# A hybrid decoder layer on eight cores: 64 rows on every core, or 128 rows on four, with GpSimd gathering the weights

## The chip, the cores and the metric

The kernel runs on the 8 cores of one Trainium2 chip. A core has TensorE (matrix products into PSUM, 8 banks of 128 x 512 f32), VectorE, ScalarE, GpSimd and SyncE, its own SBUF and 16 DMA engines. Cores 0 to 3 are one die, 4 to 7 the other; cores 2w and 2w+1 are a pair. Each core is given its own copy of all weights in HBM. The metric is the device time in microseconds of the slowest core. Engines wait for each other on semaphores; a DMA adds 16 to its semaphore when it has landed.

## The reference

One layer, all in f32, D = 2048, 512 tokens, one sequence:

```
n = rms_norm(x, g_mix);  z = n @ w_in                       # 2048 x 8704
q, k, v, B, C, h, gate_a, gate_c = split(z)                 # 1024,256,256,1024,1024,1024,2048,2048
q, k = partial_rope(q), partial_rope(k)
y_attn = sliding_window_attention(q, k, v, sinks) @ w_attn_o   # 16 heads of 64, 4 kv heads, window 128
y_conv = (B * causal_conv3(C * h)) @ w_conv_o
h1 = x + (sigmoid(gate_a) * y_attn + sigmoid(gate_c) * y_conv) @ w_out
h2 = h1 + cross_attention(rms_norm(h1, g_x), rms_norm(mem, g_mem)) # 4 heads of 128, 256 memory tokens
h3 = h2 + (silu(g) * u) @ w_down,   g, u = rms_norm(h2, g_ffn) @ w_gate_up   # width 5632
out = rms_norm(h3, g_final)
```

## The kernel before, in words

**Tiling.** Each of the 8 cores computes 64 tokens (T = 64) and the 128 tokens ahead of them as halo, for keys, values and the convolution's last two rows. The 64 rows are held folded: partitions 0 to 63 have the left half of the columns, 64 to 127 the right half. Hence a weight product has a stationary operand of 128 x 64 (64 tokens, one tile of 128 rows of D) and is made twice, once for each half of the columns, into PSUM partitions 0 to 63 and 64 to 127; the two use different columns of TensorE's array. A product in f32 shows as two records in the trace.

**Weights.** All weights are laid out as 248 slots of [128, 2048] f32 (1 MiB). SyncE (L326) issues them in order into a ring of 16 slots in SBUF; slot n waits (L332) until slot n - 16 is used, and the last matmul of a slot adds to its `slot_used` semaphore. The order of slots is the order of TensorE's program: queries, keys and values, conv C and h, conv B, the two gates, memory keys and values, conv and attention output projections, w_out, cross queries, cross output, gate/up in six groups, down. Helpers: `narrow` (L402), `wide` (L377), `wide_by_columns` (L389).

**The halo and the memory.** The halo's normalised rows are transposed on TensorE and multiplied by the same slots: L440 for keys and values (128*128, 512 columns), L460 for the last 32 rows of conv C and h, as 32-column tiles. The memory tokens' keys and values (L570) are made by three fp32r products with operands split into a high and a low part by ScalarE and VectorE.

**Small steps.** Products and rows are turned by TensorE transposes against an identity (L367, L613 and others); ScalarE and VectorE evacuate PSUM (L730, L909, L1052). The squares of a row's two halves are summed by a one-column product (L358, L719). VectorE and ScalarE are in order, each with its own list. At the end h3 is squared, normalised, and stored by SyncE and ScalarE. GpSimd has no work of its own.

Of the kernel before, what the change touches and what calls it, by code (L numbers as in the profile page):

```python
# [7 lines left out]
F32 = mybir.dt.float32  # L27
F32R = mybir.dt.float32r
# [4 lines left out]
NCORES = 8  # L33
P = 128
D = 2048
SEQ = 512
T = SEQ // NCORES
HALO = 128
# [6 lines left out]
QH = NQ // 2  # L45
# [7 lines left out]
XHD = 128  # L53
XW = XH * XHD
FF = -(-8 * D // (3 * 256)) * 256
FT = FF // P
GROUP = 1024
GROUPS = -(-FF // GROUP)
EPS = 1e-6
NEG = -1.0e30  # L60
BANK = 512
KEYS = 2 * HALO
CONSTS = P + KEYS + 2 * ROT + 1


SLOT = 2048
RING = 16
S_Q = 0
S_KV = S_Q + D * NQ * HD // (P * SLOT)
S_CONV = S_KV + D * 2 * NKV * HD // (P * SLOT)  # L70
S_CB = S_CONV + 2 * D * CONV // (P * SLOT)
S_GA = S_CB + D * CONV // (P * SLOT)
S_GC = S_GA + KT
S_MEM = S_GC + KT
S_CONVO = S_MEM + D * 2 * XW // (P * SLOT)
S_ATTNO = S_CONVO + CT
S_OUT = S_ATTNO + CT
S_XQ = S_OUT + KT
S_XO = S_XQ + XH
S_FFN = S_XO + XH  # L80
S_DOWN = S_FFN + 2 * D * FF // (P * SLOT)
SLOTS = S_DOWN + FT
SPLITS = 4

LAST_PIECES = ((0, BANK), (BANK, BANK + BANK // 2), (BANK + BANK // 2, 2 * BANK))


def group_width(i):
    return min(GROUP, FF - GROUP * i)


def group_slots(i):

    return D * group_width(i) // (P * SLOT)


def gate_slot(i):
    return S_FFN + sum(2 * group_slots(j) for j in range(i))


def natural(k):

    return KT // 2 * (k % 2) + k // 2


def build_program():
    nc = bass.Bass("TRN2", target_bir_lowering=False)

    def given(name, shape):
        return nc.dram_tensor(name, shape, F32, kind="ExternalInput").ap()  # L110

    x_own_d = given("x_own", [P, D // 2])
    x_halo_d = given("x_halo", [HALO, D])
    mem_d = given("mem_rows", [MT, P, D])
    consts_d = given("consts", [P, CONSTS])
    params_d = given("params", [P, 4 * KT + QH + TAPS * CT])
    g_final_d = given("g_final_halves", [2, D // 2 + P])
    weights_d = given("weights", [SLOTS, P, SLOT])
    out_d = nc.dram_tensor("out_folded", [P, D // 2], F32, kind="ExternalOutput").ap()

    with ExitStack() as ctx:
# [9 lines left out]
        def put(name, shape):  # L131

            offset = used_bytes[0]
            used_bytes[0] += -(-int(np.prod(shape[1:])) * 4 // 32) * 32
            return at(name, offset, shape)

        def over(name, other, extra, shape, dtype=F32):

            return at(name, places[other] + extra, shape, dtype)
# [4 lines left out]

        ring = put("ring", [P, RING, SLOT])
        x_halo = put("x_halo", [P, D])
        halo_junk = put("halo_junk", [P, D])
        mem_rows = [over("mem_rows0", "x_halo", 0, [P, D]), over("mem_rows1", "halo_junk", 0, [P, D])]
        vx = over("vx", "x_halo", 0, [P, MT, XW])
        hid_t = over("hid_t", "x_halo", 0, [P, FT, T])  # L150
        halo_t = put("halo_t", [P, KT, HALO])
        w_lo = over("w_lo", "halo_t", 0, [P, SPLITS, XW], F32R)
        probs = over("probs", "halo_t", 0, [P, QH, KEYS])
        silu = over("silu", "halo_t", 0, [P, 2, BANK])
        hid = over("hid", "halo_t", 4 * KB, [P, 2, BANK])
        h = put("h", [P, D // 2])
        x_t = put("x_t", [P, KT, T])
        g_final = put("g_final", [P, D // 2])
        kx = over("kx", "g_final", 0, [P, XH, NMEM])
        sg_attn = put("sg_attn", [P, D // 2])  # L160
        y = over("y", "sg_attn", 0, [P, D // 2])
        sg_conv = put("sg_conv", [P, D // 2])
        junk = over("junk", "sg_conv", 0, [P, D // 2])
        k_own = put("k_own", [P, NKV, 2, HD])
        k_halo = put("k_halo", [P, NKV, 2, HD])
        v_own = put("v_own", [P, NKV, HD])
        v_halo = put("v_halo", [P, NKV, HD])
        q = put("q", [P, QH, HD])
        w_hi = over("w_hi", "q", 0, [P, SPLITS, XW], F32R)
        q_t = put("q_t", [P, QH // 2, 2, T])  # L170
        k_t = put("k_t", [P, NKV, KEYS])
        probs_t = put("probs_t", [P, 2, QH, 2, T])
        merged_t = over("merged_t", "probs_t", 0, [P, KT, T])
        mem_hi = over("mem_hi", "probs_t", 0, [P, 2, NMEM], F32R)
        mem_lo = over("mem_lo", "probs_t", 2 * KB, [P, 2, NMEM], F32R)
        kx_rows = over("kx_rows", "probs_t", 4 * KB, [P, MT, XW])
        attn_t = over("attn_t", "k_halo", 0, [P, CT, T])
        cc = put("cc", [P, BANK])
        conv_v = put("conv_v", [P, BANK])
        cb = put("cb", [P, BANK])  # L180
        conv_halo = put("conv_halo", [P, BANK])
        v_t = put("v_t", [P, CT, TAPS - 1 + T])
        conv_tmp = over("conv_tmp", "cc", 0, [P, CT, T])
        conv_t = over("conv_t", "conv_v", 0, [P, CT, T])
        g_halves = over("g_halves", "cc", 0, [2, D // 2 + P])
        xq = over("xq", "cc", 0, [P, 2, XHD])
        xq_t = over("xq_t", "cc", KB, [P, 2, 2, T])
        xp = over("xp", "conv_v", 0, [P, 2, NMEM])
        xp_t = over("xp_t", "cb", 0, [P, 2, MT, 2, T])
        xo_t = over("xo_t", "conv_halo", 0, [P, XH, T])  # L190
        consts = put("consts_s", [P, CONSTS])
        params = put("params_s", [P, 4 * KT + QH + TAPS * CT])
        rope_tmp = over("rope_tmp", "v_t", 0, [P, 4, QH, HALF])
        halo_c = put("halo_c", [P, 4, 2, TAPS - 1])
        pairs = put("pairs", [P, P])
        stats = put("stats", [P, 64])
# [6 lines left out]
        sinks = params[:, 4 * KT:4 * KT + QH]  # L203
        conv_w = [params[:, 4 * KT + QH + CT * i:4 * KT + QH + CT * i + CT] for i in range(TAPS)]

        taken = [0]

        def stat(n):
            taken[0] += n
            return stats[:, taken[0] - n:taken[0]]  # L210

        sq = [stat(2) for _ in range(4)]
        var = [stat(1) for _ in range(7)]
        rms = [stat(1) for _ in range(7)]
        newton = stat(1)
        soft = put("soft", [P, 5, QH])
        row_max, neg_max, row_sum, sink_exp, inv_sum = (soft[:, i, :] for i in range(5))
        xsoft = put("xsoft", [P, 4, 2])
        sq_mem = put("sq_mem", [P, MT, 2])
        q_scale, table_warm = stat(1), stat(1)  # L220
        assert base + used_bytes[0] <= nc.sbuf_usable_end, (base + used_bytes[0], nc.sbuf_usable_end)

        bank = [ctx.enter_context(nc.psum_tensor(f"bank{i}", [P, BANK], F32)) for i in range(8)]

# [5 lines left out]
        s_mem = [sem(f"mem_loaded{i}") for i in range(MT)]  # L230
# [5 lines left out]
        s_pairs = sem("pairs_ready")  # L236
        s_pads = sem("pads_cleared")
        s_sq = [sem(f"{n}_squares_ready") for n in ("x", "h1", "h2", "h3")]
        s_halo_sq = sem("halo_squares_ready")
        s_mem_sq = sem("mem_squares_ready")  # L240
        s_pair = sem("squares_paired")
# [5 lines left out]
        s_halo_n = sem("halo_normalised")  # L247
        s_haloT = sem("halo_transposed")
        s_halo_t = sem("halo_t_ready")
        s_q_out = sem("q_copied")  # L250
        s_kv_out = sem("own_kv_copied")
        s_kvh_out = sem("halo_kv_copied")
        s_rope = sem("q_then_k_turned")
        s_qkT = sem("q_then_k_transposed")
        s_qk_t = sem("q_t_then_k_t_ready")
        s_mem_n = sem("mem_normalised")
        s_memT = sem("mem_transposed")
        s_mem_t = sem("mem_parts_ready")
        s_w_hi = sem("weights_hi_ready")
        s_w_lo = sem("weights_lo_ready")  # L260
        s_w_parts = sem("weights_parts_used")
        s_kx_rows = sem("xkey_rows_copied")
        s_kxT = sem("xkeys_transposed")
        s_cc_out = sem("conv_c_copied")
        s_ch_out = sem("conv_halo_copied")
        s_v = sem("conv_v_ready")
        s_cb_out = sem("conv_b_copied")
        s_vT = sem("conv_v_transposed")
        s_v_t = sem("v_t_ready")
        s_chT = sem("conv_halo_transposed")  # L270
        s_ch_c = sem("conv_halo_h_copied")
        s_cbT = sem("conv_b_transposed")
        s_conv_t = sem("conv_t_ready")
# [4 lines left out]
        s_probsT = sem("probs_transposed")  # L278
        s_probs_t = sem("probs_t_ready")
        s_sga = sem("attention_gate_ready")  # L280
        s_sgc = sem("conv_gate_ready")
        s_heads = sem("heads_done")
        s_attn_t = sem("attn_t_ready")
        s_merged = sem("merged_ready")
        s_mergedT = sem("merged_transposed")
        s_merged_t = sem("merged_t_ready")
        s_kx = sem("xkeys_copied")
        s_h = sem("residual_halves_added")
        s_xq_out = sem("xq_copied")
        s_xqT = sem("xq_transposed")  # L290
        s_xq_t = sem("xq_t_ready")
# [5 lines left out]
        s_xp_t = sem("xprobs_t_ready")  # L297
        s_vx = sem("xvalues_copied")
        s_xheads = sem("xheads_done")
        s_xo_t = sem("xo_t_ready")  # L300
# [917 lines left out]
```

## Time and profile before

| | |
|---|---|
| median of 3 runs | 801.72 us (800.06 to 803.8) |
| the profiled execution, slowest core | span 799.0 us |
| spans of the 8 cores in it | 793.7 to 799.0 us |
| TensorE busy | 573.6 us (72%) |
| VectorE, ScalarE, GpSimd busy | 88.6, 69.9, 0.2 us |
| DMA | 264.96 MB, mean 332 GB/s |
| weight slots | 247 of 1024 KB, and one in three pieces |

The span runs from a core's first instruction to its last; the profiled execution has no other time of its own, and the runs were timed apart from it. A line of instructions has the place in the code, the engine, the operation, the written and read tensors, and a count. Matmuls are pipelined, so a record's own length overlaps the next one's: what a product costs in a stream is read from the distance between starts. "128*64 128x512" is a stationary operand of 128 rows and 64 columns and a moving one of 128 x 512. PEld is the load of the stationary operand, which lies beside products. PEclk is the granted share of TensorE's 2.4 GHz.

### The profile page before, as it was taken

What the parts mean: (1) busy time and instruction counts of PE and PEld (TensorE: products, weight loads), DVE (VectorE), ACT (ScalarE), POOL (GpSimd) and SP (SyncE); (2) the same over time, 40 slices, a digit from 0 to 9 for tenths busy, and PEclk for the clock granted to TensorE, in tenths of its full rate; (3) what the DMA queues carried; (4) which work ended last, traced back from release to release, by engine and by line L of the source; (5) the groups of instructions that cost most, each with busy time, mean ns of one, the idle gap of its engine ahead of it and who ended that gap; (6) DMA issues with size and microseconds to landing.
All of it is one profiled execution on the core that took longest, in us unless ns stands there. A gap on an engine that the chain in (4) does not pass through costs nothing.

```text
span 799.0 us, 6911 instructions; the slowest of 8 cores (793.7 to 799.0 us)
## 1 busy us (share of the span) xinstructions
PE 573.6 (72%) x2662; PEld 224.5 (28%) x2662; DVE 88.6 (11%) x195; ACT 69.9 (9%) x134; POOL 0.2 (0%) x4
## 2 busy tenths in 40 slices
PE   4798897667679999765986656666566667656665
PEld 1242232123138734223421212112112232112112
DVE  1203002102027711011100000000000000000001
ACT  2003010202024401002100000000000000000000
POOL 0000000000000000000000000000000000000000
PEclk9999999999999999998899999999999999999998
DMA  8999999999999999999999999999999999999992
GB/s 260 345 342 340 328 346 340 341 341 336 345 340 337 342 338 341 343 342 338 334 346 345 334 333 344 341 343 334 339 341 343 337 325 348 341 343 333 339 336 101
DMA packets 37571, 264.96 MB, mean 332 GB/s; under 512 B 4258, under 2 KB 4898, under 8 KB 5540
## 3 DMA queue, kind: packets, MB, share of 16 engines
q1 hardware_dynamic: 37104, 264.00, 97.2%
q10 hardware_dynamic: 436, 0.53, 0.3%
q8 instruction: 22, 0.36, 0.2%
q14 instruction: 9, 0.07, 0.0%
HBM read 263.99 MB, written 0.52 MB: 331 GB/s over the span
## 4 chain that ended last, share of the span: by engine, by line
SPq 73%; DMA 13%; PE 10%; issue 2%; DVE 1%; ACT 1%; DVEq 0%; ACTq 0%
SPq L339 72%; DMA ring<-weights 13%; PE bank L570 5%; PE bank L377 2%; PE bank L389 1%; SPq L346 1%; PE bank L647 0%; PE bank L553 0%; SPq L332 0%; PE bank L402 0%; PE bank L536 0%; PE bank L711 0%; ACT L854 0%; PE bank L641 0%; PE bank L634 0%
## 5 line engine op out<-in xcount | busy, mean ns | idle before, releaser
L402 PE MATMUL bank<-ring,x_t 128*64 128x512 f32 (+1 forms) x960 | 209.7, 562 | 106.5 <-DMA ring<-weights 102.8
L402 PEld LDWEIGHTS bank<-ring,x_t 128*64 128x64 f32 x960 | 70.3, 137 | 237.8 <-issue 234.6
L377 PE MATMUL bank<-ring,hid_t 128*64 128x512 f32 x344 | 86.2, 621 | 44.8 <-DMA ring<-weights 44.7
L377 PE MATMUL bank<-ring,x_t 128*64 128x512 f32 x256 | 61.6, 601 | 32.6 <-DMA ring<-weights 32.5
L377 PEld LDWEIGHTS bank<-ring,hid_t 128*64 128x64 f32 x344 | 25.4, 139 | 104.8 <-issue 104.8
L377 PEld LDWEIGHTS bank<-ring,x_t 128*64 128x64 f32 x256 | 18.4, 136 | 74.4 <-issue 74.4
L454 PE MATMUL bank<-ring,x_t 128*64 128x512 f32 x128 | 29.2, 597 | 5.0 <-DMA ring<-weights 5.0
L377 PE MATMUL bank<-ring,merged_t 128*64 128x512 f32 x112 | 26.0, 598 | 8.6 <-DMA ring<-weights 8.1
L570 PE MATMUL bank<-w_hi,mem_hi 128*128 128x512 f32 x64 | 27.1, 424 | 1.7 <-DVE w_lo L1031 1.7
L570 PE MATMUL bank<-w_lo,mem_hi 128*128 128x512 f32 x64 | 25.7, 401 | 0.0
L570 PE MATMUL bank<-w_hi,mem_lo 128*128 128x512 f32 x64 | 25.7, 401 | 0.0
L874 ACT ACTIVATE silu<-bank,stats 128x512 f32<-128x512 f32 (+1 forms) x6 | 3.9, 651 | 230.4 <-PE bank L402 230.4
L730 ACT ACTIVATE w_hi<-ring 128x512 fp32r<-128x512 f32 x32 | 19.9, 633 | 26.2 <-PE bank L570 26.2
L1031 DVE TENSOR_TENSOR w_lo<-ring,w_hi 128x512 fp32r<-128x512 f32 x32 | 20.5, 683 | 0.0
L1092 DVE SCALAR_TENSOR_TENSOR hid<-bank,stats,silu 128x512 f32<-128x512 f32 (+1 forms) x6 | 4.2, 706 | 137.6 <-PE bank L402 137.6
L1083 DVE COPY hid_t<-bank 128x512 f32<-128x512 f32 (+1 forms) x6 | 3.9, 647 | 122.8 <-PE bank L662 122.8
L454 PEld LDWEIGHTS bank<-ring,x_t 128*64 128x64 f32 x128 | 9.7, 136 | 24.5 <-issue 24.5
L460 PE MATMUL bank<-ring,halo_t 128*32 128x512 f32 x128 | 15.4, 598 | 0.0
L377 PEld LDWEIGHTS bank<-ring,merged_t 128*64 128x64 f32 x112 | 8.3, 136 | 25.0 <-issue 25.0
L440 PE MATMUL bank<-ring,halo_t 128*128 128x512 f32 x32 | 14.8, 605 | 0.0
L1104 DVE TENSOR_TENSOR g_final<-bank,g_final 128x512 f32<-128x512 f32 x2 | 1.4, 691 | 121.0 <-ACT junk L745 121.0
L745 ACT ACTIVATE junk<-bank 128x512 f32<-128x512 f32 x2 | 1.2, 597 | 147.0 <-PE bank L711 147.0
(186 smaller groups left out, 297.7 us busy)
## 6 DMA issues: line engine op xcount, KB each, us to landing
ring<-weights SPq DMA_DIRECT2D x247, 1024.0 KB, 33.6
mem_rows<-mem_rows SPq DMA_DIRECT2D x2, 1024.0 KB, 33.1
x_halo<-x_halo SPq DMA_DIRECT2D x1, 1024.0 KB, 12.4
h<-x_own SPq DMA_DIRECT2D x1, 512.0 KB, 6.2
ring<-weights SPq DMA_DIRECT2D x1, 512.0 KB, 32.3
ring<-weights SPq DMA_DIRECT2D x2, 256.0 KB, 27.5
out_folded<-y SPq DMA_DIRECT2D x1, 256.0 KB, 2.1
out_folded<-y ACTq DMA_DIRECT2D x1, 256.0 KB, 2.3
```

Of the source, the lines that this page charges most:

```text
L339: sp.dma_start(slot(n), weights_d[n]).then_inc(s_loaded[n % RING], 16)
L346: sp.dma_start(mem_rows[mt][:, :], mem_d[mt]).then_inc(s_mem[mt], 16)
L377: mm = nc.tensor.matmul(banks[c][half * T:half * T + T, :], left, slot(n)[:, col:col + BANK], start=first, stop=last)
L389: mm = nc.tensor.matmul(banks[c][half * T:half * T + T, :], left(k), slot(n + k)[:, col:col + BANK], start=k == first, stop=k == last)
L402: mm = nc.tensor.matmul(bk[half * T:half * T + T, 0:width], left(k), slot(n)[:, col:col + width], start=k == 0, stop=k == KT - 1)
L440: mm = nc.tensor.matmul(bank[6][:, :], halo_t[:, k, :], slot(n)[:, BANK * i:BANK * i + BANK], start=k == 0, stop=k == KT - 1)
L454: nc.tensor.matmul(bk[half * T:half * T + T, :], row(k), slot(m)[:, col:col + BANK], start=k == 0, stop=k == KT - 1)
L460: mm = nc.tensor.matmul(bank[3][32 * part:32 * part + 32, :], halo_t[:, k, HALO - 32:HALO], slot(m)[:, col:col + BANK], start=k == 0, stop ...
L570: mm = nc.tensor.matmul(xkv_bank[c][mt][:, :], rows, w[:, j % SPLITS, :], start=k == 0 and i == 0, stop=k == KT - 1 and i == 2)
L730: return nc.scalar.activation(out, src, ACT.Copy, scale=scale)
L1031: low = nc.vector.tensor_tensor(w_lo[:, j % SPLITS, :], slot(S_MEM + k // 2)[:, col:col + XW], w_hi[:, j % SPLITS, :], ALU.subtract)
L1092: nc.vector.scalar_tensor_tensor(hid[:, i % 2, 0:w], bank[(7, 6)[i % 2]][:, 0:w], rms[5], silu[:, i % 2, 0:w], ALU.mult, ALU.mult).then_in ...
```

## The change

The program is rewritten. Core 2w works on 128 tokens (T = 128), rows 128w to 128w + 127; core 2w + 1 runs the same program, and only the output of the even cores is used. Rows are no longer folded. A slot now holds four tiles of 128 rows by one block of 512 columns, and one product takes each with a stationary operand of 128 x 128:

```diff
-            def narrow(n, tiles, width, left, bk):
-                pe.wait_ge(*loaded(n))
-                for i, k in enumerate(tiles):
-                    for half in range(2):
-                        col = 2 * width * i + half * width
-                        mm = nc.tensor.matmul(bk[half * T:half * T + T, 0:width], left(k), slot(n)[:, col:col + width],
-                                              start=k == 0, stop=k == KT - 1)
-                mm.then_inc(s_used[n % RING], 1)
+            def slot_products(n, ks, left, bk, first, last):
+                pe.wait_ge(*loaded(n))
+                for i, k in enumerate(ks):
+                    mm = nc.tensor.matmul(bk[:, :], left(k), slot(n)[:, quarter(i)], start=k == first, stop=k == last)
+                mm.then_inc(s_used[n % RING], 1)
+            def column_block(n, tiles, left, bk):
+                for s in range(tiles // PIECES):
+                    slot_products(n + s, range(PIECES * s, PIECES * s + PIECES), left, bk, 0, tiles - 1)
```

The weights, again 248 slots of 1 MiB, come by indirect DMAs that GpSimd issues into a ring of 12. The table `places` has, for each slot, 128 row numbers; on an odd core every number is out of bounds, so that the gather moves nothing. The ring is cleared first, six slots each by VectorE and ScalarE.

```diff
+        @block.gpsimd
+        def _(pool):
+            pool.wait_ge(s_places, 16)
+            bound = pool.to_reg(SLOTS * P - 1)
+            for n in range(SLOTS):
+                if n >= RING:
+                    pool.wait_ge(*used(n - RING))
+                else:
+                    pool.wait_ge(s_zero[n % 2], n // 2 + 1)
+                pool.indirect_dma_start(
+                    out=slot(n), out_offset=None, in_=weights_d,
+                    in_offset=bass.IndirectOffsetOnAxis(ap=places_s[:, n:n + 1], axis=0),
+                    bounds_check=bound, oob_is_err=False).then_inc(s_loaded[n % RING], 16)
...
+            for n in range(1, RING, 2):
+                nc.scalar.memzero(slot(n)).then_inc(s_zero[1], 1)
...
+            for n in range(0, RING, 2):
+                nc.vector.memset(slot(n), 0.0).then_inc(s_zero[0], 1)
...
+    table = np.arange(SLOTS * P, dtype=np.uint32).reshape(SLOTS, P).T
+    work, idle = np.ascontiguousarray(table), np.full((P, SLOTS), SLOTS * P, np.uint32)
```

SyncE keeps x, the halo and the memory, which come transposed from HBM (`x_halo_t`, `mem_t`), so their TensorE transposes go. The halo's and the memory's squares are made by ScalarE and summed by products with ones; the memory's norm is applied to the finished keys and values. The fp32r splits go: memory keys and values are plain f32 products, two tiles of 128 memory tokens against each slot.

```diff
+            def memory_products(n, s, banks):
+                pe.wait_ge(*loaded(n))
+                for mt in range(MT):
+                    for i in range(4):
+                        k = 4 * s + i
+                        mm = nc.tensor.matmul(banks[mt][:, :], mem_t[:, k, mt * P:mt * P + P], slot(n)[:, quarter(i)],
+                                              start=k == 0, stop=k == KT - 1)
+                mm.then_inc(s_used[n % RING], 1)
...
+            pe.wait_ge(s_memt, 1)
+            for s in range(KS):
+                memory_products(S_XK + s, s, bank[0:2])
+                if s == 1:
+                    h_transposed(1, 3)
+            pe.wait_ge(s_h, 3)
+            for s in range(KS):
+                pe.wait_ge(s_xt, 4 + s + 1)
+                slot_products(S_XQ + s, range(4 * s, 4 * s + 4), row, bank[2], 0, KT - 1)
```

Attention is made in two waves of eight heads with the gate products between them; w_out, cross output and down go by four column blocks of 512 each, gate and up by eleven blocks of 512. Each result of four tiles is turned by four transposes. The memory values come after the cross queries, with the cross scores between their slots. The last norm's squares are taken per column block, and the result is written as two halves of 1024 columns, one by VectorE and SyncE, one by ScalarE.

## Rows read from the trace of the kernel before

**Rows 1.** The page's head, and its part 1: busy us, share, instructions.

```profile
span 799.0 us, 6911 instructions; the slowest of 8 cores (793.7 to 799.0 us)
PE 573.6 (72%) x2662; PEld 224.5 (28%) x2662; DVE 88.6 (11%) x195; ACT 69.9 (9%) x134; POOL 0.2 (0%) x4
```

**Rows 2.** The chain that ended last, by engine: shares of the span.

```profile
SPq 73%; DMA 13%; PE 10%; issue 2%; DVE 1%; ACT 1%; DVEq 0%; ACTq 0%
```

**Rows 3.** Windows, 500 to 600 us: busy (instructions) by engine, PEclk, DMA share, GB/s.

```profile
500.00:600.00 100.00, 63.30 (x266) 19.14 (x264) 2.88 (x4) 1.37 (x2) 0.00 (x0) 1.00 1.00 340
```

**Rows 4.** Timeline, gate/up slots: start us, us, engine, line, count, [idle before].

```profile
561.11 1.94 PE L402 MATMUL bank<-ring,x_t 128*64 128x512 f32 x8 [2.33 <-DMA ring<-weights]
563.74 1.94 PE L402 MATMUL bank<-ring,x_t 128*64 128x512 f32 x8 [0.70 <-DMA ring<-weights]
```

**Rows 5.** Timeline, L440's first burst and what follows it.

```profile
41.22 3.70 PE L440 MATMUL bank<-ring,halo_t 128*128 128x512 f32 x8
41.76 0.19 PEld L440 LDWEIGHTS bank<-ring,halo_t 128*128 128x128 f32 x1 [0.24 <-issue]
...
43.91 0.19 PEld L440 LDWEIGHTS bank<-ring,halo_t 128*128 128x128 f32 x1 [0.24 <-issue]
44.85 1.95 PE L435 MATMUL bank<-ring,x_t 128*64 128x256 f32 x16
```

**Rows 6.** Timeline, output projections back to back.

```profile
283.69 9.18 PE L377 MATMUL bank<-ring,conv_t 128*64 128x512 f32 x42
292.71 7.47 PE L377 MATMUL bank<-ring,attn_t 128*64 128x512 f32 x34
```

**Rows 7.** Groups by form on TensorE: count | busy us, mean ns | idle before.

```profile
L460 PE MATMUL bank<-ring,halo_t 128*32 128x512 f32 x128 | 15.4, 598 | 0.0
L495 PE MATMUL bank<-k_t,q_t 64*64 64x256 f32 x32 | 2.0, 383 | 0.0
L536 PE MATMUL bank<-probs_t,v_halo 128*64 128x256 f32 x8 | 1.3, 382 | 0.0
L719 PE MATMUL bank<-stats,pairs 128*128 128x1 f32 x8 | 1.2, 248 | 0.4 <-ACT junk L745 0.3
L613 PE MATMUL bank<-consts_s,kx_rows 128*128 128x128 f32 x8 | 1.1, 280 | 0.0
```

**Rows 8.** Timeline, the start.

```profile
1.46 0.27 DVE L931 MEMSET k_t<- 128x256 f32 x1
11.42 1.29 DVE L909 TENSOR_TENSOR x_t<-bank,params_s 128x512 f32<-128x512 f32 x2 [3.60 <-DMA params_s<-params]
12.96 3.68 PE L402 MATMUL bank<-ring,x_t 128*64 128x512 f32 x8 [3.35 <-DVE x_t L909]
14.45 1.91 ACT L751 ACTIVATE halo_junk<-x_halo 128x2048 f32<-128x2048 f32 x1 [4.68 <-DMA x_halo<-x_halo]
20.89 1.28 DVE L948 TENSOR_SCALAR x_halo<-x_halo,stats 128x2048 f32<-128x2048 f32 x1
```

**Rows 9.** Timeline, the cross-attention's output products.

```profile
382.64 8.98 PE L389 MATMUL bank<-ring,xo_t 128*64 128x512 f32 x32 [0.73 <-ACT xo_t L730]
```

**Rows 10.** Timeline, the end; then a store from the DMA issues.

```profile
790.79 1.92 PE L711 MATMUL bank<-ring,hid_t 128*64 128x512 f32 x12
795.31 1.00 DVE L1112 TENSOR_SCALAR y<-g_final,stats 128x512 f32<-128x512 f32 x2
...
out_folded<-y SPq DMA_DIRECT2D x1, 256.0 KB, 2.1
```

**Rows 11.** SyncE's first slot issue (timeline); slot issues: count, KB, us to landing.

```profile
1.51 0.42 SPq L339 DMA_DIRECT2D ring<-weights  x1
...
ring<-weights SPq DMA_DIRECT2D x247, 1024.0 KB, 33.6
```

**Rows 12.** Windows, 400 to 450 us, first of core 3, then of core 4.

```profile
400.00:450.00 50.00, 41.85 (x151) 12.06 (x152) 1.70 (x7) 3.46 (x4) 0.00 (x0) 0.81 0.99 335
400.00:450.00 50.00, 34.72 (x150) 10.45 (x146) 1.17 (x4) 1.97 (x2) 0.00 (x0) 1.00 1.00 344
```

More of the change, by code:

```diff
@@ L33 @@
 NCORES = 8
+WORKERS = 4
 P = 128
@@ L73 @@
[L73 to L98, printed above, removed]
@@ L154, in build_program @@
[L154 to L163, printed above, removed]
+        h = put("h", [P, D])
@@ L525, in _ @@
-            pe.wait_ge(s_sga, 2)
-            for k in range(KT):
-                wide(S_GC + k, k, row(k), bank[4:6], k == 0, k == KT - 1)
-            pe.wait_ge(s_probs_t, 4)
-            heads = probs_t[:, :, :, :, :].rearrange("p c (e j) a t -> p c e j a t", e=2)
-            for half in range(2):
+                        mm = nc.tensor.matmul(bank[4 + 2 * e + j // 2][:, j % 2 * KEYS:j % 2 * KEYS + KEYS],
+                                              q_t[r, 4 * w + j, :], k_t[r, 2 * w + j // 2, :], start=True, stop=True)
@@ L670, in _ @@
+            for i in range(FB):
+                n = S_FFN + 2 * KS * i
                 if i >= 2:
                     pe.wait_ge(s_silu, i - 1)
[L673 to L678 removed]
@@ new lines, in exps, with gate @@
+            def exps(w):
+                act.wait_ge(s_max, w + 1)
+                for i in range(WAVE):
+                    nc.scalar.activation(probs[:, i, :], probs[:, i, :], ACT.Exp, bias=neg_max[:, i:i + 1],
+                                         accum_out=row_sum[:, i:i + 1])
+                nc.scalar.activation(sink_exp, sink_exp, ACT.Exp).then_inc(s_exp, 1)
+            def gate(sg, c, bk, n, ready):
+                act.wait_ge(*used(n))
+                nc.scalar.activation(sg[:, quarter(c)], bk[:, :], ACT.Sigmoid, scale=own).then_inc(ready, 1)
@@ new lines, in _ @@
+            exps(0)
+            act.wait_ge(*used(S_B + 2 * KS - 1))
+            copy(cb[:, 1, :], bank[3][:, :], own).then_inc(s_cb, 1)
+            for j in range(2):
+                act.wait_ge(s_vT, j + 1)
+                copy(v_t[:, 4 * j:4 * j + 4, TAPS - 1:TAPS - 1 + P], bank[j][:, :].rearrange("p (k t) -> p k t", k=4)
+                     ).then_inc(s_vt, 1)
+            gate(sg_attn, 0, bank[2], S_GA + KS - 1, s_sga)
+            act.wait_ge(s_chT, 1)
+            copy(halo_h[:, :, :, :],
+                 bank[0][:, :].rearrange("p (b a t) -> p b a t", b=4, a=4)[:, :, 2:4, 32 - TAPS + 1:32]).then_inc(s_chh, 1)
@@ new lines, in _ @@
+            act.wait_ge(s_xqT, 1)
+            copy(xq_t[:, :, :].rearrange("p i t -> p (i t)"), bank[7][:, :]).then_inc(s_xqt, 1)
+            act.wait_ge(s_xm, 1)
+            for i in range(XH):
+                e = nc.scalar.activation(xp[:, i, :], bank[i // 2][:, i % 2 * NMEM:i % 2 * NMEM + NMEM], ACT.Exp,
+                                         bias=xsoft[:, 1, i:i + 1], scale=P ** -0.5, accum_out=xsoft[:, 2, i:i + 1])
+            e.then_inc(s_xe, 1)
+            act.wait_ge(*used(S_XV + KS - 1))
@@ L1107, in _ @@
[L1107 to L1112 removed]
+            for c in range(QUARTERS):
+                add(c, bank[c], S_XO + c)
@@ L1203 @@
-    memory = np.ascontiguousarray(np.asarray(mem)[0].reshape(MT, P, D))
+    pick = np.repeat(np.eye(QUARTERS, dtype=np.float32), P, axis=1)
+    last = np.concatenate([np.asarray(g_final).reshape(QUARTERS, BANK), pick], axis=1)
+    memory = tiles_of_rows(np.asarray(mem)[0])
+    table = np.arange(SLOTS * P, dtype=np.uint32).reshape(SLOTS, P).T
+    work, idle = np.ascontiguousarray(table), np.full((P, SLOTS), SLOTS * P, np.uint32)
+    weights = weights.reshape(SLOTS * P, SLOT)
     in_maps = []
-    for c in range(NCORES):
+    for core in range(NCORES):
+        w = core // 2
@@ L1211 @@
+            "places": (work, idle)[core % 2],
         })
     res = run_bass_kernel_spmd(_PROGRAM[0], in_maps, core_ids=list(range(NCORES)))
-    out = np.empty((1, SEQ, D), np.float32)
-    for c in range(NCORES):
-        y = res.results[c]["out_folded"]
-        out[0, T * c:T * c + T] = y.reshape(2, T, D // 2).transpose(1, 0, 2).reshape(T, D)
-    return out
+    return np.concatenate([res.results[2 * w]["out_rows"] for w in range(WORKERS)], axis=0)[None]
```

1302 lines of the change are left out of this document (596 added, 706 removed).

## The prediction

> **What bounds the kernel now.** I read the page's head and chain of waits first. One execution spans 799.0 us on the slowest core and TensorE is busy 72% of it [rows 1]; the chain of work that ended last is 73% SyncE's queue issuing weight slots and 13% a slot in flight, with 10% TensorE [rows 2]. Then the stretches: 500 to 600 us has the 16 DMA engines at a share of 1.00 and 340 GB/s, TensorE at 63.30 of 100 us [rows 3]. The timeline says the same per slot: the eight records of a gate/up slot take 1.94 us, and TensorE then stands idle until the next slot lands, 0.70 to 2.33 us [rows 4]. So a slot of 1 MiB costs 1.048576 MB / 0.340 = 3.08 us of memory time and 1.7 to 1.9 us of TensorE. The kernel is bound by its weight stream: 248 x 3.08 = 765 us, plus 4.3 MB of other inputs.
>
> **What the change does to each side.** Eight cores with 64 rows each become four workers with 128 rows each; the odd cores run the same program on cleared slots. There are still 248 slots of 1 MiB for a worker. A slot still carries 4 x 512 columns of 128-row weights, but the stationary operand is now 128 x 128, where it was 128 x 64 with two column halves of the array working side by side. So the question is the price of a 128*128, 512-column f32 product.
>
> The trace has that form: the halo's keys and values, L440. A product is two records. In a burst the weight loads start at 41.76, ..., 43.91 us, five pitches of 0.43 us [rows 5], so a product costs 0.86 us. The 128*64 form, back to back, takes 9.02 us for 42 records (283.69 to 292.71), 0.215 a record, 0.43 a product [rows 6]: half. The column halves are concurrent now and the wide form gives nothing on top. A slot after the change costs 4 x 0.86 = 3.44 us of TensorE against 8 x 0.215 = 1.72 before. That is more than the 3.08 us a slot costs at today's DMA rate with both cores of a pair loading. **The bound moves to TensorE whether or not the odd core's silence gives the worker any bandwidth.** Bounds of a product: 0.86 (steady) and 3.63/4 = 0.91 (whole L440 burst with its change of form, 41.22 to 44.85 [rows 5]); I take 0.86, as the new stream is uniform. The other end adds 992 x 0.05 = 50 us.
>
> **The sum.** Weight products: 248 slots x 4 x 0.86 = 853 us. TensorE's other work, every term in the same stream:
> - halo keys and values, 16 x 0.86 = 13.8 (not shortened: a worker has one halo of 128 rows as before);
> - conv halo, same 64 products of 32 columns as before, 15.4 (L460 [rows 7]);
> - memory keys and values: a slot serves two 128-row tiles, so 32 products beyond the four a slot counted above, x 0.86 = 27.5. This replaces 192 fp32r products and their splits;
> - memory squares: 32 one-column products are 64 records; the nearest row is L719, 1.2/8 = 0.15 a record, 9.6;
> - transposes: 16 + 8 + 8 + 20 + 32 + 16 + 16 + 8 + 4 + 8 + 16 + 44 = 196 of 128x128; L613 has eight in 1.1 us, 0.14 each, 27;
> - four rows of g_final, four products that add the residual, 8 x 0.86 = 6.9;
> - scores 2 x 2.0 = 4 (L495, half the concurrency); heads: twice the columns of L536's 1.3 + 1.3, 5; cross scores 4 x 0.43 = 1.7; cross heads 16 short records as transposes, 2.2; the halo's sum 0.3.
>
> That is 113, so 966 us of TensorE.
>
> Start: x_t was written at 11.42 and the first weight product came at 12.96 [rows 8]. Now twelve slots must be cleared ahead of the rest, six on VectorE and six on ScalarE, and x is 1 MB. A clear of 2048 columns is not in the trace; between 1.28 us (L948, a 2048-column scalar product) and 8 x 0.27 = 2.2 us (L931's memset, 256 columns), six make 8 to 13 us before VectorE can gain x_t. ScalarE's six, by L751's 1.91 us, take 11.5, which delays the norm but lies beside 28 us of query products. I take the first product at 14 us; 2.2 of that is the 16 transposes already counted: 12. The first eight records took 3.68 us where later ones take 1.94 [rows 8]; the same slow start over more work, 3 us.
>
> Waits inside: most evacuations have a column block of 4 x 3.44 = 13.8 us of other products beside them. The open places are the softmax into the cross heads (the vx copies, then two probability copies, about 2.5 us less the 1 us of transposes), the xo copy 0.6, and the residual addition into the third stage, 1 us: 4 us with rounding. A poor clock after them, as at the xo products (32 records in 8.98 where 6.9 would do [rows 9]), I leave to the range, since TensorE no longer comes to them nearly idle.
>
> Tail: the last product started at 790.79 and ended at 792.71, the span at 799.0 [rows 10], 6.3 us; the results are now 1024 columns per engine, 0.7 more: 7.
>
> 966 + 12 + 3 + 4 + 7 = 992 us of span. The page gives an execution by its span alone; the median of the runs, 801.72, is 2.7 above the 799.0, and I add that: **995 us**, 24% slower. VectorE and ScalarE, 88.6 and 69.9 us busy before, roughly double and stay far below it.
>
> **What of the gathers.** The trace has no DMA issued by GpSimd. A wait on a used slot and an issue stand 248 times on its queue, nothing else, and the product needs one per 3.44 us. Lower end: SyncE's issue, 0.42 us [rows 11]: hidden. Upper end: each gather runs alone, 3.08 us of transfer at 340 GB/s plus the 2.1 us in which a 256 KB store landed [rows 10], 5.2 us. I take hidden: today's queue has slots landing 33.6 us after issue [rows 11], far deeper than one, and the ring of 12 still gives 12 x 3.44 = 41 us of notice.
>
> **Rivals.**
> 1. *Supply becomes the bound, slower still.* If gathers don't overlap, 248 x 5.2 + 15 = 1305 us. It decides from 3.9 us a gather (966/248); a mild case of 4.2 us gives 1060. For it: no row shows such a queue. Against it: issue and transfer are separate in every queue that is shown. The Trainium skill, SBUF — State Buffer, "SBUF: two separate sides" (the "DVE blocks DMA" trap) says that GpSimd can't write descriptors while VectorE runs a copy-like operation in its two-port mode, which speaks against gathers; no row here shows it. By it the clearing at the start and a few copies would hold the queue, within the 41 us of notice. Chance 0.10.
> 2. *The memory stream stays the bound and is faster: the other side.* A 128*128 product would have to run at the 0.43 us of the 128*64 one. Then TensorE needs 248 x 1.72 + 113 = 540, and the time is the stream's: 264.3 MB at 340 gives 777 + 15 = 792 (within 0.5% to 1% of now), at twice that, the pair's whole rate, 389 and TensorE's 565 would hold. It decides where a slot's products fall under 3.08 us. For it: 265 MB for one core of a pair instead of two is half the pair's traffic. Against it: the pitch of L440's records, whose 32 come in four bursts like [rows 5]. The Trainium skill, HBM Reference, "Specifications (TRN2)", gives 358 GB/s a core with both loading and about 425 alone; the trace's 340 agrees with the first, and by the second the estimate of the stream would be 622 us, which matters only under this rival. Chance 0.03, of which 0.01 no change.
> 3. *TensorE bound, at a lower clock.* Core 3 was granted 0.81 over 400 to 450 us where core 4 had 1.00 [rows 12]; it cost nothing in a stream bound by memory. Now 0.81 for 140 us costs 140 x 0.19/0.81 = 33 us on the working core that it hits: 1028. For it: TensorE is busy near 97%. Against: four arrays work on data, four on zeros. Chance 0.15.
> 4. *Odd cores load all the same.* Then 340 GB/s stays, 3.08 < 3.44, and the time is the forecast's. It is no case of its own in the time, only in the trace.
>
> **Chances.** Forecast 0.72, lower clock 0.15, supply 0.10, faster 0.03. Low end: no waits, first product at 12 us, 853 + 105 + 10 + 2 + 6 + 1 = 977, less 1% for a product a touch under 0.86: 967. High end: the lower clock or half of the 50 us, with a mild case of supply: 1060. What this measurement can tell from no change is about 0.5%, 4 us; faster 0.02, within it 0.01, slower 0.97.
>
> **What would show it.** TensorE busy over 95% of the span, idle ahead of weight products near zero and not laid to the DMA; the chain mostly TensorE; 128*128 products at 0.43 us a record; DMA of a working core near 264.5/990 = 267 GB/s, in bursts at the rate of free slots, and of an odd core near nothing; landing from issue a few us, not 30. I am wrong if records come closer than 0.43 us, or if TensorE waits for ring slots in the middle of the span.

## The result, and the profile after

The changed kernel takes 996 us (median of four executions 996.01; the kernel before, on the same chip, 801.4): 24% slower, a ratio of 1.243 with a 95% interval of 1.240 to 1.245. I had said 995. One of the four executions took 1097.56 us, with a granted clock of 0.90 on the cores of one die, where the others had 0.99; executions of that kind are left out of the comparisons, which is why `sync_queue` below rests on two executions and `two_halves` on one.

The page of the changed kernel, its head, the busy shares, the chain by engine, and two groups (line, engine, operation, tensors, count | busy us, mean ns | idle before):

```profile
span 994.1 us, 6656 instructions; the slowest of 8 cores (989.6 to 994.1 us)
PE 970.2 (98%) x2558; PEld 439.9 (44%) x2558; DVE 96.8 (10%) x159; ACT 96.6 (10%) x172; POOL 249.9 (25%) x252
...
PE 97%; DMA 1%; ACT 0%; issue 0%; DVE 0%; DVEq 0%; ACTq 0%; POOLq 0%
...
L315 PE MATMUL bank<-ring,x_t 128*128 128x512 f32 x1120 | 489.9, 597 | 3.7 <-DMA ring<-weights,places 3.7
L288 POOL DMA_INDIRECT ring<-weights,places x248 | 249.7, 1007 | 695.1 <-PE bank L315 548.2
```

Against [rows 1, 2]: TensorE went from 72% to 98% of the span, and the chain from 73% SyncE's queue and 13% DMA to 97% TensorE. The weight products on x_t have 3.7 us of idle time ahead of them in all, every bit of it before the first one. GpSimd's queue is the one that waits, 548 us of it for TensorE to free a slot.

The windows of two cores (length, busy (instructions) of PE, PEld, DVE, ACT, POOL, then PEclk, DMA share, GB/s): core 6, a worker, over one stretch, and core 7, its idle partner, over another.

```profile
600.00:650.00 50.00, 50.00 (x123) 22.44 (x122) 2.70 (x4) 1.72 (x3) 13.84 (x14) 1.00 0.86 302
```

```profile
400.00:600.00 200.00, 197.47 (x515) 91.37 (x514) 16.02 (x36) 21.21 (x42) 44.49 (x45) 1.00 0.02 1
```

TensorE fills the whole 50 us, and the worker's DMA engines, at 1.00 and 340 GB/s in [rows 3], now run at 0.86 and 302. 302 GB/s is a slot per 3.47 us, TensorE's pace. The odd core moves 1 GB/s and is as busy on TensorE as the worker: it computes on zeros at full length, and it ends within 5 us of it.

The timeline of the worker, the start (start us, us, engine, line, operation, count, [idle before]):

```profile
4.92 1.13 POOL L288 DMA_INDIRECT ring<-weights,places  x1 [4.22 <-issue]
12.41 1.76 DVE L779 MEMSET ring<- 128x2048 f32 x1 [0.38 <-PE bank L309]
14.09 2.42 DVE L757 TENSOR_TENSOR x_t<-bank,params_s 128x512 f32<-128x512 f32 x4
16.78 7.53 PE L315 MATMUL bank<-ring,x_t 128*128 128x512 f32 x11 [3.73 <-DMA ring<-weights,places]
```

A clear of a slot on VectorE took 1.76 us, in my bounds of 1.28 and 2.2, and the sixth of them held x_t until 14.09. The first product came 2.7 us after that, and its last wait was for the first slot: its gather had waited for the table of row numbers, which landed at 3.89, and was issued at 4.92; beside x, the halo and the next gathers it landed 11.7 us later.

### The profile page after: what moved, and what is told of

It is laid out like the page before. It is cut to its first block, busy times and chain, and to the rows that moved or that the text cites. A ratio compares the mean times of both kernels' runs of the same rounds, so it can differ in the third digit from the quotient of the medians.

```text
span 994.1 us, 6656 instructions; the slowest of 8 cores (989.6 to 994.1 us)
## 1 busy us (share of the span) xinstructions
PE 970.2 (98%) x2558; PEld 439.9 (44%) x2558; DVE 96.8 (10%) x159; ACT 96.6 (10%) x172; POOL 249.9 (25%) x252
## 4 chain that ended last, share of the span: by engine, by line
PE 97%; DMA 1%; ACT 0%; issue 0%; DVE 0%; DVEq 0%; ACTq 0%; POOLq 0%
PE bank L315 77%; PE bank L359 6%; PE bank L484 6%; PE bank L309 2%; PE bank L361 2%; PE bank L350 1%; PE bank L347 1%; DMA ring<-weights,places 1%; PE bank L441 1%; PE bank L380 0%; PE bank L536 0%; PE bank L395 0%; PE bank L571 0%; DMA places<-places 0%; PE bank L520 0%
## 5 line engine op out<-in xcount | busy, mean ns | idle before, releaser
L315 PE MATMUL bank<-ring,x_t 128*128 128x512 f32 x1120 | 489.9, 597 | 3.7 <-DMA ring<-weights,places 3.7
L288 POOL DMA_INDIRECT ring<-weights,places x248 | 249.7, 1007 | 695.1 <-PE bank L315 548.2
L315 PEld LDWEIGHTS bank<-ring,x_t 128*128 128x128 f32 x1120 | 212.8, 192 | 268.2 <-issue 268.1
L315 PE MATMUL bank<-ring,hid_t 128*128 128x512 f32 x352 | 152.0, 592 | 0.0
L315 PEld LDWEIGHTS bank<-ring,hid_t 128*128 128x128 f32 x352 | 66.8, 190 | 83.7 <-issue 83.7
L359 PE MATMUL bank<-ring,x_t 128*128 128x512 f32 x128 | 58.9, 603 | 0.0
L484 PE MATMUL bank<-ring,mem 128*128 128x512 f32 x128 | 55.8, 592 | 0.0
L315 PE MATMUL bank<-ring,merged_t 128*128 128x512 f32 x128 | 55.6, 592 | 0.0
L359 PEld LDWEIGHTS bank<-ring,x_t 128*128 128x128 f32 x128 | 23.1, 190 | 34.3 <-issue 34.3
L315 PEld LDWEIGHTS bank<-ring,merged_t 128*128 128x128 f32 x128 | 24.1, 190 | 29.2 <-issue 29.2
L315 PE MATMUL bank<-ring,attn_t 128*128 128x512 f32 x64 | 28.1, 592 | 0.0
L315 PE MATMUL bank<-ring,conv_t 128*128 128x512 f32 x64 | 28.1, 592 | 0.0
L347 PE MATMUL bank<-ring,x_t 128*128 128x512 f32 x32 | 14.4, 592 | 0.0
```

The costliest lines, as they stand in the source:

```text
L288: pool.indirect_dma_start(out=slot(n), out_offset=None, in_=weights_d, in_offset=bass.IndirectOffsetOnAxis(ap=places_s[:, n:n + 1], axis=0 ...
L315: mm = nc.tensor.matmul(bk[:, :], left(k), slot(n)[:, quarter(i)], start=k == first, stop=k == last)
L347: nc.tensor.matmul(bank[2][:, :], row(k), slot(n)[:, quarter(i)], start=k == 0, stop=k == KT - 1)
L359: nc.tensor.matmul(bank[4 + i][:, :], row(k), slot(n)[:, quarter(i)], start=k == 0, stop=k == KT - 1)
L484: mm = nc.tensor.matmul(banks[mt][:, :], mem_t[:, k, mt * P:mt * P + P], slot(n)[:, quarter(i)], start=k == 0, stop=k == KT - 1)
```

## The experiments

Each edit is against the changed kernel unless it says otherwise. The kernel before measured 798.5 us on the chips of the first two groups and 811.4 on that of the last one.

### Does the freed bandwidth carry the time? `odd_loads`

```diff
-            "places": (work, idle)[core % 2],
+            "places": work,
```

> The changed kernel, but the odd cores gather all 248 slots too (every core has the working table; the odd cores' sums are then on real weights, and only the even cores' output is used, as in the change). Theory, TensorE is the bound: a slot costs TensorE 3.44 us and the stream of a core with both of a pair loading 1.049 MB / 340 GB/s = 3.08 us, so nothing moves: 994 to 999 us, TensorE busy 98%, the odd core's DMA at about 267 GB/s like the even one's. Rival, the change lives on the freed bandwidth: the stretch at 25 to 50 us, which drew 422 GB/s, and later refills fall behind, TensorE waits for slots, and the time rises past 1010 us. If data on the odd cores' arrays lowered the granted clock, it would show as a clock under 0.99 and about 1% per 0.01.

Measured: 996.92 us, against 996.01 for the changed kernel on another chip. First the window of the changed kernel's worker with its partner silent:

```profile
25.00:50.00 25.00, 25.00 (x61) 11.24 (x60) 6.38 (x14) 1.57 (x3) 9.57 (x8) 1.00 1.01 422
```

The windows of core 1 and then core 0 of this run, both loading:

```profile
25.00:50.00 25.00, 25.00 (x61) 11.14 (x60) 6.47 (x14) 1.58 (x3) 8.36 (x7) 1.00 1.00 339
600.00:900.00 300.00, 300.00 (x728) 134.54 (x727) 8.64 (x12) 10.69 (x19) 85.05 (x86) 1.00 0.95 299
```

```profile
25.00:50.00 25.00, 25.00 (x61) 11.15 (x61) 6.46 (x14) 1.57 (x3) 8.34 (x7) 1.00 1.00 342
```

The early refill is at 340 GB/s where the changed kernel had 422, and TensorE is full in it all the same. What the odd core's silence frees is not used: the time differs by 0.9 us, across two chips. Real data on the odd arrays cost no clock beyond 0.002 either (0.988 to 0.992 in the profiled execution, against 0.990 to 0.993).

### Do the gathers cost anything? `sync_queue`

```diff
-        @block.gpsimd
-        ...
+            for n in range(SLOTS):
+                if n >= RING:
+                    sp.wait_ge(*used(n - RING))
+                sp.dma_start(slot(n), weights_d[P * n:P * n + P, :]).then_inc(s_loaded[n % RING], 16)
+                ...
-            for n in range(1, RING, 2):
-                nc.scalar.memzero(slot(n)).then_inc(s_zero[1], 1)
-            for n in range(0, RING, 2):
-                nc.vector.memset(slot(n), 0.0).then_inc(s_zero[0], 1)
```

> The changed kernel, but SyncE issues all weight slots as plain DMAs on every core: no gathers, no table, no clearing of the ring (all eight cores load). Theory: the gathers, 1.0 us each on a queue that needs one per 3.44 us, hide wholly, and only the start moves: first weight product at 12 to 13 us instead of 16.78, so 991 to 993 us. Rival, each gather costs TensorE something (late slots, SBUF traffic of descriptors): the gain is over 10 us, 985 or less. Second rival: the first slot was late because of the traffic of x and the halo, not the clearing, and nothing is gained: 996.

Measured: 994.55 and 995.82 us. The start in its timeline:

```profile
12.77 3.67 PE L304 MATMUL bank<-ring,x_t 128*128 128x512 f32 x8 [0.79 <-DVE x_t L744]
18.69 6.66 PE L304 MATMUL bank<-ring,x_t 128*128 128x512 f32 x11 [2.25 <-DMA ring<-weights]
```

The first product came at 12.77, in the foreseen place, and then the next slot was late by 2.25 us behind x and the halo. It is earlier for two reasons that this run changes together: the first slot is issued at 1.51 and not at 4.92, since it waits for no table, and x_t no longer waits for the clearing; here x_t waited for `params`, 10.1 us in flight. So my theory had the time of the first product and not its whole cause, and the second rival, the traffic, took back most of the 4 us. Gathers, table and clearing together cost about 1 us of 996 against the changed kernel, and 1.7 us against `odd_loads`, which ran on the same chip with all eight cores loading as here.

### What is the price of a product? `one_half` and `two_halves`

```diff
-                    mm = nc.tensor.matmul(bk[:, :], left(k), slot(n)[:, quarter(i)], start=k == first, stop=k == last)
+                    cols = P if k in (first, last) else P // 2
+                    mm = nc.tensor.matmul(bk[0:cols, :], left(k)[:, 0:cols], slot(n)[:, quarter(i)],
+                                          start=k == first, stop=k == last)
```

> The changed kernel with the weight products of its common helper made with only the first 64 columns of the stationary operand, except the first and last of each sum, so half of each sum's rows lack most of their terms (left out on purpose: half of the work). Theory: the price is by columns streamed, four passes of 512, and a 64-column product alone costs 0.86 us like a 128-column one; half price came before only because two ran side by side: 996 us plus a change of form twice per sum (0.11 us each by L440's first record, some 60 sums): about 1009, range 996 to 1020. Rival, a 64-column product costs 0.43 us by itself: about 750 products x 0.43 = 320 us less TensorE, so 640 to 680 us, bound by the gathers' stream.

Measured: 1017.42 us, with 770 of the 992 weight products at half of their stationary columns. Its timeline, one gate/up stretch:

```profile
699.44 21.30 PE L316 MATMUL bank<-ring,x_t 128*64 128x512 f32 x48
720.58 0.60 PE L309 MATMUL bank<-consts_s,hid 128*128 128x128 f32 x4
```

48 records in 21.14 us are 0.44 each, 0.88 a product: a product of 64 stationary columns standing alone costs what one of 128 costs. The time is not the 640 to 680 us of a price by stationary columns. It is 8 us over what I expected for the changes of form, a term I had sized at 0.11 us a change from one record: the trace has 110 wide products in 55 sums, so two changes each, and 21.4 us over 110 changes are 0.19 each.

```diff
-                    mm = nc.tensor.matmul(bk[:, :], left(k), slot(n)[:, quarter(i)], start=k == first, stop=k == last)
+                    for c in (0, 64):
+                        mm = nc.tensor.matmul(bk[c:c + 64, :], left(k)[:, c:c + 64], slot(n)[:, quarter(i)],
+                                              start=k == first, stop=k == last)
```

> The changed kernel with each weight product of its common helper made as two products of 64 stationary columns, into PSUM partitions 0 to 63 and 64 to 127, both against the same 512 columns of the slot. Same result. Theory: the two run side by side, 0.43 us a record pair, so a pair costs 0.86 to 0.87 us as the wide product does: 996 to 1008 us. Rival, side by side works only where the two read different weights, as in the kernel before: they run one after the other, about 1.7 us a pair and 1800 us in all. Second rival, the wide form wastes something that the halves don't: under 985 us.

Measured: 1004.16 us. Its timeline:

```profile
599.55 20.77 PE L316 MATMUL bank<-ring,x_t 128*64 128x512 f32 x96
```

96 records in 20.77 us are 0.216 each, the pitch of [rows 6]; two products side by side cost 0.865 us together, like one wide one. So the row form of the kernel before was never dearer than the wide form: a product costs an array the same time per row in both forms, and the change takes half of the arrays away.

### What would the freed bandwidth be worth? `half_work`, `half_work_odd_loads`

```diff
                 for i, k in enumerate(ks):
+                    if i in (1, 2):
+                        continue
...
-                for i in range(4):
+                for i in (0, 3):
```

> The changed kernel with two of the four products of every weight slot left out (second and third), except in the conv C and h stage; every slot is still loaded. TensorE's own time falls to about 541 us (232 slots x 2 x 0.86 = 399, conv stage 16 x 3.44 = 55, the rest about 87). So the stream is the bound and shows what a lone core of a pair can draw through GpSimd's gathers. Theory, by the 421 GB/s of the stretch of 25 to 50 us: 264.6 MB / 421 = 628 us plus start and tail, 640 to 655 us. Rival, the gathers or the ring of 12 hold it at the 340 GB/s of the kernel before: 778 + 20 = 798 us. Second rival, GpSimd's queue at 1.3 us a slot binds only at 322 us, so it does not.

> As half_work, but the odd cores gather all slots too. Theory, the pair shares its memory: 264.6 MB / 340 = 778 us plus 15 to 25 us of start and tail, 793 to 805 us, like the kernel before. Rival, the 340 was the limit of SyncE's queue and not of the pair: the time stays where half_work has it, near 645 us.

Measured: 673.22 and 807.57 us (the kernel before 798.51). Part 2 of each page, GB/s by slices, and the chain; first `half_work`:

```profile
GB/s 273 425 421 420 421 284 228 276 423 422 422 421 420 422 421 422 420 422 422 421 422 419 422 422 422 422 422 421 422 421 422 421 422 422 416 422 422 422 416 94
...
DMA 47%; PE 45%; issue 3%; DVE 2%; ACT 2%; POOL 1%; POOLq 0%; DVEq 0%; SPq 0%; ACTq 0%
```

then `half_work_odd_loads`:

```profile
GB/s 260 340 340 344 338 340 265 328 342 346 345 328 347 344 341 343 335 343 339 346 339 338 340 342 346 338 335 346 340 344 342 339 336 340 346 340 340 339 335 83
...
DMA 70%; PE 25%; issue 2%; ACT 1%; DVE 1%; POOL 0%; POOLq 0%; SPq 0%; DVEq 0%; ACTq 0%
```

A lone core draws 421 to 422 GB/s through the gathers, a core beside a loading partner 340. With half of TensorE's weight products out of the way the odd cores' silence is worth 134 us. (The Trainium skill, HBM Reference, "Specifications (TRN2)", has about 425 alone and 358 shared; the trace agrees with the first within 1% and is 5% under the second.) `half_work` came 18 us over the top of my range: three slices at 284, 228 and 276 GB/s, in which the conv stage, left whole, held TensorE while the ring of 12 was full. At 16.7 us a slice that is 19 us of stream not used; I had treated stages as if an early surplus could be kept, and the ring keeps 12 slots of it.

### Where does GpSimd's queue begin to count? `pool_slow3`, `pool_slow8`

Both have a ring of 11 slots, one less than the changed kernel.

```diff
+                for m in range(SLOW):
+                    nc.gpsimd.memset(pool_junk[:, :], 0.0).then_inc(s_slow, 1)
+                    pool.wait_ge(s_slow, SLOW * n + m + 1)
                 pool.indirect_dma_start(
```

> The changed kernel with three memsets of 512 columns on GpSimd ahead of every gather, each waited for, and a ring of 11 slots. GpSimd's memsets of this size are in no trace; a 128x512 VectorE memset would be about 0.45 us, so 3 x 0.5 to 0.7 with the waits, and with the gather's 1.29 us 2.8 to 3.4 us a slot. Theory: up to about 3.9 us a slot (966 us of TensorE over 248) GpSimd's queue hides behind the products, so 996 to 1002 us. Rival, the queue's time adds to the path: about 996 + 248 x 1.5 = 1370 us.

> As pool_slow3 with eight memsets: 1.29 + 8 x 0.5 to 0.7 = 5.3 to 6.9 us a slot on GpSimd's queue. Theory: beyond 3.9 us the queue is the bound and the time is 248 times its period plus about 20 us: 1330 to 1730 us, to be compared with the period that the trace shows. Rival, the bound lies elsewhere (the ring of 11 gives enough notice at any period): 996 us.

Measured: 996.58 and 1725.06 us. Timelines of GpSimd, first with three memsets, then with eight:

```profile
601.87 1.83 POOL L292 MEMSET pool_junk<- 128x512 f32 x3
604.47 1.00 POOL L294 DMA_INDIRECT ring<-weights,places  x1 [0.78 <-POOL pool_junk L292]
605.47 1.83 POOL L292 MEMSET pool_junk<- 128x512 f32 x3
```

```profile
603.68 5.04 POOL L292 MEMSET pool_junk<- 128x512 f32 x8
609.50 1.00 POOL L294 DMA_INDIRECT ring<-weights,places  x1 [0.78 <-POOL pool_junk L292]
610.50 4.40 POOL L292 MEMSET pool_junk<- 128x512 f32 x7
```

A period of 3.60 us a slot (601.87 to 605.47) costs nothing that shows, though it is longer than the 3.44 us of a slot's products: the ring carries the surplus into the stages with other work, as the mean of 3.9 us said. A period of 6.82 us (603.68 to 610.50) gives 248 x 6.82 = 1691 us and a time of 1725. The queue decides from some period between these two; the 3.9 us that the prediction gave to its first rival lie there, and no run narrows it further. A plain gather's period is 1.3 us.

### The other half of the change alone: `before_idle_odd`, `before_gathers`

The kernel before, 64 rows a core, with GpSimd's gathers, a ring of 15 cleared in the same way, and the last slot in one piece. `before_idle_odd` leaves out the odd cores' half of the tokens.

```diff
-                sp.dma_start(slot(n), weights_d[n]).then_inc(s_loaded[n % RING], 16)
+                pool.indirect_dma_start(
+                    out=slot(n), out_offset=None, in_=weights_d,
+                    in_offset=bass.IndirectOffsetOnAxis(ap=places_s[:, n:n + 1], axis=0),
+                    bounds_check=bound, oob_is_err=False).then_inc(s_loaded[n % RING], 16)
...
+            "weights": weights, "places": (work, idle)[c % 2],      # before_idle_odd
+            "weights": weights, "places": work,                     # before_gathers
```

> The kernel before (64 rows a core, 128*64 products), with the change's other half alone: GpSimd gathers the slots by a table into a cleared ring of 15, and the odd cores' tables point nowhere. So only the even cores compute their 64 tokens, and the output of the odd ones is left out: half of the tokens. It prices the freed bandwidth by itself. Theory: a lone core draws 421 GB/s, 264.5 MB / 421 = 628 us; TensorE's own work, 1.72 us a slot plus memory and small steps, is about 560 us and lies under it except at the memory stage; with a start some 5 us later for the clearing, 645 to 665 us. Rival, 128*64 products with their many small waits can't follow a slot per 2.49 us, TensorE or the ring sets the pace: 690 to 760 us. Second rival, no gain without full ring of 16 and SyncE's queue: 800 us.

> As before_idle_odd, but all eight cores gather (same output as the kernel before): what the gathers, the clearing and the ring of 15 cost by themselves when the stream is the bound. Theory: both cores of a pair share 680 GB/s, and 340 a core is no limit of SyncE's queue: the kernel before plus the later start, 5 to 8 us, so 803 to 810 us. Rival, GpSimd's descriptors or the landing of each gather cost a share of the stream: more than 3%, 825 us or above.

Measured: 651.78 us, a ratio of 0.806 (0.801 to 0.811) to the kernel before, and 814.46 us, 1.004 (1.002 to 1.006). The head of `before_idle_odd` and its slots in the timeline:

```profile
span 647.4 us, 6941 instructions; the slowest of 8 cores (567.5 to 647.4 us)
```

```profile
562.20 1.94 PE L381 MATMUL bank<-ring,hid_t 128*64 128x512 f32 x8 [0.55 <-DMA ring<-weights,places]
564.68 1.94 PE L381 MATMUL bank<-ring,hid_t 128*64 128x512 f32 x8 [0.55 <-DMA ring<-weights,places]
```

A slot lands every 2.48 us now, and the 64-row products wait 0.55 us for it. So the change falls into two parts that were never balanced: silencing the odd cores takes the worker to 652 us, and giving it the partner's 64 rows takes it to 996. The odd core of this run ends at 567.5, which is what the program takes for 64 rows without any stream; doubling its weight products alone adds 248 x 8 x 0.215 = 427 us, and the 994 us of this estimate are where the changed kernel lies. With the gathers but no silence nothing is gained or lost but 3 us, less than the 5 to 8 us that I gave to the later start.

## Why the prediction was right, and which of its terms were off

**The bound.** Right, and it was the whole of the answer. The one form in the old trace that the new kernel would consist of, L440 [rows 5], had a pitch of 0.43 us a record, and the new kernel runs 1120 such records on x_t in 489.9 us, 0.437 each with the slow start in them. That this is above 3.08 us a slot made the verdict independent of the bandwidth, and `odd_loads` shows it.

**The sum, term by term.** In us, by groups of the profile after:

| term | predicted | measured |
|---|---|---|
| weight products (992) | 853 | 869 |
| halo k and v; conv halo | 13.8; 15.4 | 14.4; 17.0 |
| memory, second tile | 27.5 | 27.9 |
| memory squares | 9.6 | 10.1 |
| transposes | 27 | 28.7 |
| residual and g_final products, scores, heads, halo's sum | 20 | 20.7 |
| TensorE in all | 966 | 970.2 |
| TensorE idle at the start | 12 | 13.1 |
| slow start of the products | 3 | in the 970.2 |
| waits inside | 4 | 2.5 |
| after the last product | 7 | 8.3 |
| span | 992 | 994.1 |
| beside the span | 2.7 | 1.5 |

A group counts the overlap of a record's end with the next group, so the rows add up to 988, 18 more than the union of 970.2. The weight products are low by 16 in that count, and part of the 16 is this overlap. Half of it lies on x_t: 489.9 where 1120 x 0.43 is 482, the slow start among it. 4 us lies in the conv stage, where each slot changes between the wide form and the halo's 32 columns (58.9 for 128 records, 55 at the plain pitch). The first product was put at 14 us and came at 16.78. I took x_t for the last wait, and it was the first slot, 11.7 us in flight; this put 1 us more into the idle time. The 16 transposes ahead of it took 3.65 us, where I had counted 2.2 for them: they had a slow start of their own. The tail was short by 1.3 us; I added only 0.7 for the wider results, and the store of 512 KB by ScalarE alone took 3.7 us to land where a 256 KB one took about 2.1 [rows 10]. These errors of 1 to 3 us had both signs and cancelled in part; that 995 and 996 agree to 1 us is luck, as the bounds of the working were some 1% and more apart.

**Waits inside.** The places were the right ones:

```profile
498.71 1.06 PE L309 MATMUL bank<-consts_s,xp 128*128 128x128 f32 x8
501.32 2.02 PE L520 MATMUL bank<-xp_t,vx 128*128 128x128 f32 x16 [1.55 <-ACT xp_t L579]
504.32 13.97 PE L315 MATMUL bank<-ring,xo_t 128*128 128x512 f32 x32 [0.98 <-ACT xo_t L579]
```

1.55 us for the probabilities' copies, 0.98 for xo, and nothing at the residual addition, to which I had given 1 us. After them the products run at full clock, 13.97 us for 32 records, where the cross-attention of the kernel before was followed by a slow stretch [rows 9].

**The rivals.** Supply as the bound: a gather took 1.0 us, between my ends of 0.42 and 5.2 and near the lower, and `pool_slow3` and `pool_slow8` enclose the threshold. The hold by VectorE that I named under it, and expected of the clearing, did not come there: the gather at 6.35 us, beside a MEMSET from 5.99 to 7.75, took 0.99 us. Other VectorE operations did hold gathers, by up to 1.4 us each (last section), and TensorE never waited for that. The stream as the bound at a halved price of products: ruled out by `one_half`; the 792 us that I gave for it with 340 GB/s has its match in `half_work_odd_loads`, 807, since there TensorE's work is near what that rival supposed. A lower clock: the worker shown above was granted 0.99 over its run. Odd cores that load all the same: they don't, and it would not have mattered.

## What to carry to other kernels

Before giving a core twice the rows for the sake of a faster stream, price the product in the new form from any row that has it: packed pairs of 64-column products already fill the array, so doubling the rows doubles TensorE's time, and the gain in bandwidth (421 against 340 GB/s here, a slot in 2.49 us instead of 3.08) is kept only where the doubled products stay under the faster stream. A resource freed by an edit is worth only what the next bound leaves of it: here 1.72 us of products hid under 3.08 us of stream, and 3.44 us did not. Split such a change into its two halves on the chip; each half alone says in one run what the whole hides.

## What the runs showed of the hardware that I had not expected

**A gather that begins beside a VectorE product of two SBUF operands ends late.** Of the 248 gathers 243 took 0.99 to 1.00 us and the first 1.13. The other four, at 23.80, 37.76, 203.15 and 281.82 us, each began beside a VectorE TENSOR_TENSOR with both inputs in SBUF, and each ended 0.86 to 0.87 us after that instruction did. Timeline of the changed kernel:

```profile
23.06 2.28 DVE L757 TENSOR_TENSOR halo_t<-halo_t,params_s 128x2048 f32<-128x2048 f32 x1
23.80 2.41 POOL L288 DMA_INDIRECT ring<-weights,places  x1 [3.52 <-PE bank L315]
...
278.57 4.42 DVE L757 TENSOR_TENSOR mem<-mem,params_s 128x4096 f32<-128x4096 f32 x1 [35.44 <-ACT mem_sq L669]
```

23.06 + 2.28 is 25.34, and 23.80 + 2.41 is 26.21. By these times the gather stands until the product ends and then needs 0.87 us. (The Trainium skill, SBUF — State Buffer, "Who interferes with whom", says that a VectorE instruction with two SBUF inputs contends with a GpSimd instruction that reads SBUF; the four gathers, which read their row numbers from SBUF, agree.) It cost nothing here, as a slot is asked for 41 us ahead. The same trace has the contrast: the gathers at 14.12 and 15.41 us ran beside a TENSOR_TENSOR with one input in PSUM, and the one at 278.39 began 0.18 us ahead of the product on `mem`; all three took 0.99 us. No experiment changed the VectorE instruction, so the cause is read from these coincidences and their arithmetic.

It is not only products of two SBUF operands. In `before_idle_odd` a TENSOR_SCALAR on 128x2048 f32, with one input in SBUF and its output there, did the same to a gather that began within it (28.54 us, 1.51 us long, ended 0.85 us after it), and also to one that was already under way: the gather of 66.44 began 0.29 us ahead of the instruction of 66.73 and ended at 68.14, 0.12 us after it.

**Behind a run of one-column products the clock was lower.** The 64 records of the memory's squares took 10 us, and the weight products behind them came slower (timeline of TensorE, then the window around it):

```profile
273.91 14.00 PE L315 MATMUL bank<-ring,x_t 128*128 128x512 f32 x32
287.75 10.13 PE L441 MATMUL bank<-ones,mem_sq 128*128 128x1 f32 x64
297.74 12.58 PE L315 MATMUL bank<-ring,x_t 128*128 128x512 f32 x24
...
250.00:300.00 50.00, 50.00 (x171) 28.28 (x170) 4.75 (x3) 9.88 (x14) 11.93 (x11) 0.92 0.67 247
```

32 records in 14.00 us are 0.43 each; 24 in 12.58 us are 0.52, 2 us more than their number would need. The granted clock was 0.92 over 250 to 300 us and 1.00 before. In finer windows it was 1.00 over 288 to 291 us, 0.50 (1.2 GHz) over 292 to 301, and 1.00 again from 302: the fall lies inside the one-column products, and the slow weight products are the first ones behind them. Cores 0, 2 and 4 show the same fall in the same place. No run changed these products, so that they lowered the clock is read from the order of events. I had charged the squares 9.6 us; with this they cost about 12.

**A gather that moves nothing costs GpSimd as much as one that moves 1 MiB**: 248.3 us for the 248 of core 7, whose row numbers are all out of bounds, against 249.7 for core 6.
